# Gated keys on VectorE in two half-width steps from double-buffered gates, gated queries on GpSimd

## The diff under test

- POOL's `keys` is gone, and with it the semaphore "k" and the buffer use KK.
- The gates have two buffers. `SG(j, d)` is the old buffer for j % 5 odd and `rsn[d]` for j % 5 even. The sigmoid of an item waits for the gated keys of the item two back (semaphore "Km"), not for keys of the item before. The first retention copy waits for gated keys of item j - 2.
- `gated_keys` moves from POOL to DVE. It computes (SG - 1) * BB in two scalar_tensor_tensor instructions of 128x256 for each direction, 160 instructions in all. In slots with t % 10 from 2 to 4 direction 0 stands behind six steps of stage 2 and direction 1 at the end of the slot, behind the eighth step. The other slots have places of their own.
- `gated_queries` moves from DVE to POOL, one tensor_tensor of 128x512 for each direction, in the places where POOL had `gated_keys`. It waits for "ep" and the silu of q.
- The factor (1 - lb) is folded into ACT's second exponential as a bias ln(1 - lb). One logarithm of 16 columns in ACT's setup makes it. The sign is taken up by copying the values of HGRN2 items with scale -1.

```diff
@@ ScalarE, sigmoid
-                if p is not None:
-                    aw.wait_ge(s["k"], C("k", p + (d,)))
+                u = p if j % 5 == 0 else prev_hgrn.get(p)
+                if u is not None:
+                    aw.wait_ge(s["Km"], C("Km", u + (d,)))
...
-                ac.activation(out=SG[d], in_=pz[:, :], func=AF.Sigmoid).then_inc(s["pj_act"], 1)
+                ac.activation(out=SG(j, d), in_=pz[:, :], func=AF.Sigmoid).then_inc(s["pj_act"], 1)
@@ ScalarE, second exponential
-                ac.activation(out=BB[d], in_=BB[d], func=AF.Exp, scale=-1.0).then_inc(s["en"], 1)
+                aw.wait_ge(setup_act, 4)
+                ac.activation(out=BB[d], in_=BB[d], func=AF.Exp, scale=-1.0,
+                              bias=sm(O_LOML + gcols(l, d, item(j)[1]))).then_inc(s["en"], 1)
@@ VectorE
-            def gated_queries(l, t):
+            def gated_keys(l, t, d):
...
-                vw.wait_ge(s["pj_dve"], C("pj_dve", ("q", l, j)))
-                for d in range(2):
-                    vw.wait_ge(s["ep"], C("ep", (l, j, d)))
-                    ve.tensor_tensor(out=blk(Qm[d], b), in0=QSB[j % 2], in1=EP[d], op=ALU.mult).then_inc(s["Qm"], 1)
+                vw.wait_ge(s["en"], C("en", (l, j, d)))
+                for x in range(2):
+                    m = ve.scalar_tensor_tensor(out=c3(blk(Km[d], b))[:, :, x, :], in0=c3(SG(j, d))[:, :, x, :], scalar=1.0,
+                                                in1=BB[d][:, :, x, :], op0=ALU.subtract, op1=ALU.mult)
+                m.then_inc(s["Km"], 1)
@@ VectorE, slots with t % 10 from 2 to 4
-                    gated_queries(l, t)
                     chain_steps(l, t, 2, 0, 6)
+                    gated_keys(l, t, 0)
                     ada_tiles(l, t)
                     chain_steps(l, t, 2, 6, 7)
                     chain_steps(l, t, 2, 7, 8)
+                    gated_keys(l, t, 1)
@@ GpSimd
-            def gated_keys(l, t, dd):
+            def gated_queries(l, t, d):
...
-                    po.tensor_tensor(out=c3(blk(Km[d], b)), in0=c3(KK[d]), in1=BB[d], op=ALU.mult).then_inc(s["Km"], 1)
-            def keys(l, t, dd):
...
-                    po.tensor_scalar(out=KK[d], in0=SG[d], scalar1=sm(O_NOML + o_), scalar2=sm(O_OML + o_),
-                                     op0=ALU.mult, op1=ALU.add).then_inc(s["k"], 1)
+                gw_.wait_ge(s["pj_dve"], C("pj_dve", ("q", l, j)))
+                gw_.wait_ge(s["ep"], C("ep", (l, j, d)))
+                po.tensor_tensor(out=blk(Qm[d], b), in0=QSB[j % 2], in1=EP[d], op=ALU.mult).then_inc(s["Qm"], 1)
@@ GpSimd, slots with t % 10 from 2 to 4
-                    gated_keys(l, t, 0)
-                    gated_keys(l, t, 1)
+                    gated_queries(l, t, 0)
+                    gated_queries(l, t, 1)
                     state_copies(l, t, 3)
                     clamps(l, t, 1)
                     decay_sums(l, t, 2)
                     output_scale(l, t)
-                    keys(l, t, 0)
                     decay_sums(l, t, 3)
-                    keys(l, t, 1)
```

More of the change, by code:

```diff
@@ L56 @@
 O_OML = 224
-O_NOML = 240
+O_LOML = 240
 O_THR = 256
@@ L557, in count_events @@
                         for d in range(2):
-                            for s in ("cl", "ln", "k"):
+                            for s in ("cl", "ln"):
                                 C.add(s, (l, w.proj, d))
@@ L715, in rhf @@
             return RH[:, off:off + 2 * n].bitcast(F32)
-        SG = [rhf(20480 + d * 4164, TB) for d in range(2)]
+        SG0 = [rhf(20480 + d * 4164, TB) for d in range(2)]
         EP = [rhf(22560 + d * 4164, TB) for d in range(2)]
@@ L763, in build_program @@
         rsn = [sb("rsn%d_s" % i, [128, TB], F32) for i in range(2)]
-        KK = [rsn[d][:, :] for d in range(2)]
         tn_s = sb("tn_s", [128, 2 * TB], F32)
@@ L893, in states, with SG @@
             return U[stage][:, 0:n, :] if j % 5 % 2 == 0 else U[stage][:, n:0:-1, :]
+        def SG(j, d):
+            return SG0[d] if j % 5 % 2 == 1 else rsn[d][:, :]
         def n_chunks(kind):
@@ L1542, in values_out @@
                 pv = full(("v", l, j))
-                ac.activation(out=dst, in_=pv[:, :].rearrange("p (c k) -> p c k", k=128), func=AF.Copy).then_inc(s["pj_act"], 1)
+                ac.activation(out=dst, in_=pv[:, :].rearrange("p (c k) -> p c k", k=128), func=AF.Copy,
+                              scale=-1.0 if kind == 0 else 1.0).then_inc(s["pj_act"], 1)
             def stage_states(l, t, stage):
@@ L1637, in log_gates @@
                     aw.wait_ge(s["dd"], C("dd", p + (d,)))
-                ac.activation(out=LN[d], in_=c3(SG[d]), func=AF.Ln, scale=sm(O_OML + o_),
+                ac.activation(out=LN[d], in_=c3(SG(j, d)), func=AF.Ln, scale=sm(O_OML + o_),
                               bias=sm(O_LB + o_)).then_inc(s["ln"], 1)
@@ L1921, in squares_of @@
                     square(("n1", 0, i), kc)
+            aw.wait_ge(setup_dve, 10)
+            ac.activation(out=sm(O_LOML, 16), in_=sm(O_LOML, 16), func=AF.Ln).then_inc(setup_act, 1)
             squares_of(0)
@@ L2785, in clamps @@
                         po.memset(LNT[d][:, :, :, pad:pad + 1], 0.0).then_inc(own_pool, 1)
-                    po.tensor_scalar(out=SG[d], in0=SG[d], scalar1=1.0, scalar2=sm(O_THR + gcols(l, d, item(j)[1])),
+                    po.tensor_scalar(out=SG(j, d), in0=SG(j, d), scalar1=1.0, scalar2=sm(O_THR + gcols(l, d, item(j)[1])),
                                      op0=ALU.min, op1=ALU.max).then_inc(s["cl"], 1)
-            def gated_keys(l, t, dd):
+            def gated_queries(l, t, d):
                 j = Slot(t).hgrn_gate
```

72 lines of the change are left out of this document (32 added, 40 removed).

## What the kernel has to compute

```python
def hgrn_gate(z, lb):
    f = lb + (1.0 - lb) * jax.nn.sigmoid(z)
    logf = jnp.log(jnp.maximum(f, GATE_FLOOR))
    k = (1.0 - lb) * jax.nn.sigmoid(-z)
    return heads(logf, H_A), heads(k, H_A)
...
    bcum = jnp.cumsum(gc, axis=-2)
    diff = bcum[..., :, None, :] - bcum[..., None, :, :]
    A = jnp.sum(qc[..., :, None, :] * decay * kc[..., None, :, :], axis=-1)
    S = jnp.exp(b_last)[..., 0, :, None] * S + jnp.einsum("bhsd,bhsv->bhdv", kc * jnp.exp(b_last - bcum), vc)
```

## Baseline

| | us |
|---|---|
| median of 3 runs | 2599.21 |
| lowest and highest of the runs | 2597.99 and 2750.92 |
| profiled execution | 2606.87 |
| its span on the slowest core | 2605.8 |
| spans of the 8 cores | 2579.0 to 2605.8 |
| PE busy on that core | 2257.4 (87%) |
| DVE busy | 1396.5 (54%) |
| ACT busy | 1285.2 (49%) |
| POOL busy | 833.8 (32%) |

### One profiled run, no edit

How to read it: one execution, slowest core, us unless ns; L and a number is a source line. 1 busy time by engine, 2 the same in 40 slices (tenths; PEclk the granted TensorE clock), 3 DMA queues, 4 the chain that set the end, 5 groups by cost and what they waited for, 6 DMA issues and landing times.

```text
span 2605.8 us, 48553 instructions; the slowest of 8 cores (2579.0 to 2605.8 us)
## 1 busy us (share of the span) xinstructions
PE 2257.4 (87%) x15852; PEld 1174.5 (45%) x15852; DVE 1396.5 (54%) x2728; ACT 1285.2 (49%) x2112; POOL 833.8 (32%) x938
## 2 busy tenths in 40 slices
PE   2469788978599999999996979788869999999997
PEld 1235455545244444444444545545534444444443
DVE  3567888788414343434227888787852434243422
ACT  4657767687424333333327686767763323232321
POOL 0257868686210000000006687867631000000000
PEclk9689999999799999999999999999989999999999
DMA  8666564854565566665636747476136565655463
GB/s 246 128 98 113 102 117 84 142 94 83 150 194 177 178 204 189 196 190 155 184 100 122 121 83 125 83 134 105 45 126 212 176 188 192 198 190 179 153 186 121
DMA packets 139222, 381.81 MB, mean 147 GB/s; under 512 B 12576, under 2 KB 34592, under 8 KB 136544
## 3 DMA queue, kind: packets, MB, share of 16 engines
q1 hardware_dynamic: 111040, 299.25, 37.3%
q0 software_dynamic: 27936, 79.44, 20.4%
HBM read 421.64 MB, written 74.45 MB: 190 GB/s over the span
## 4 chain that ended last, share of the span: by engine, by line
PE 65%; DVE 9%; ACT 8%; issue 8%; DMA 7%; POOL 2%; SPq 0%; DVEq 0%; ACTq 0%; POOLq 0%
PE pj L1005 58%; DVE u_s L2116 3%; PE pj L1047 2%; DMA rr_s<-xT 2%; DMA o_cat<-och_s 2%; DMA rh_s<-ada_w 2%; ACT hT_s L1502 1%; DVE och_s L2197 1%; PE pO L1161 1%; ACT rh_s L1661 1%; POOL sgg_s L2823 1%; DMA tn_s<-ada_w 1%; PE pO L1150 1%; DVE rh_s L2183 1%; DVE am_s L2524 1%
## 5 line engine op out<-in xcount | busy, mean ns | idle before, releaser
L1005 PE MATMUL pj<-hT_s,rh_s 128*128 128x512 bf16 x3520 | 769.7, 381 | 16.3 <-ACT hT_s L1502 9.8
L1005 PEld LDWEIGHTS pj<-hT_s,rh_s 128*128 128x128 bf16 x3520 | 345.2, 98 | 435.9 <-issue 25.9
L2621 DVE TENSOR_TENSOR rh_s<-pj,u_s 128x512 bf16<-128x512 f32 x220 | 152.2, 692 | 566.9 <-PE pj L1005 502.1
L1005 PE MATMUL pj<-rh_s 128*128 128x512 bf16 x1760 | 382.8, 379 | 1.9 <-DVE rh_s L2621 1.9
L1960 ACT ACTIVATE u_s<-pj 128x512 f32<-128x512 f32 x220 | 130.8, 594 | 464.1 <-PE pj L1005 463.9
L1005 PEld LDWEIGHTS pj<-rh_s 128*128 128x128 bf16 x1760 | 172.1, 98 | 210.0 <-issue 2.8
L2116 DVE SCALAR_TENSOR_TENSOR u_s<-u_s,g_s,pP 128x128 f32<-128x128 f32 x624 | 214.0, 343 | 57.7 <-PE pP L1088 13.5
L1005 PE MATMUL pj<-hT_s,hw_s 128*128 128x512 bf16 x960 | 227.0, 386 | 12.8 <-ACT hT_s L1502 7.5
L1005 PE MATMUL pj<-hT_s,rr_s 128*128 128x512 bf16 x640 | 159.2, 396 | 5.4 <-ACT rh_s L1543 2.9
L1005 PE MATMUL pj<-hT_s,gw_s 128*128 128x512 bf16 x640 | 157.8, 391 | 5.4 <-DVE rh_s L2214 2.5
L2538 DVE SCALAR_TENSOR_TENSOR rr_s<-pj,small_s,rr_s 128x512 f32<-128x512 f32 x96 | 72.1, 751 | 157.8 <-PE pj L1005 157.8
(11 more groups left out here) (191 smaller groups left out, 3581.5 us busy)
## 6 DMA issues: line engine op xcount, KB each, us to landing
rh_s<-w_up_b SPq DMA_DIRECT2D x220, 512.0 KB, 3.9
rh_s<-w_down_b SPq DMA_DIRECT2D x80, 704.0 KB, 4.3
w_up_b<-w_up POOLq DMA_DIRECT2D x44, 512.0 KB, 6.9
tn_s<-ada_w POOLq DMA_DIRECT2D x80, 256.0 KB, 5.7
rh_s<-w_out_b SPq DMA_DIRECT2D x40, 512.0 KB, 4.3
rr_s<-xT SPq DMA_DIRECT2D x8, 2048.0 KB, 15.0
ro_s<-rope SPq DMA_DIRECT2D x32, 512.0 KB, 6.2
w_down_b<-w_down POOLq DMA_DIRECT2D x16, 704.0 KB, 8.9
```

The costliest lines, as they stand in the source:

```text
L1005: i = pe.matmul(po[:, :], lhsT=w[:, kc, :], rhs=src[:, kc, :], start=(kc == 0), stop=(kc == nk - 1))
L2621: ve.tensor_tensor(out=act[:, j, :], in0=pu[:, :], in1=gate[j % 2], op=ALU.mult).then_inc(s["pj_dve"], 1)
```

## Expected

Chains of waits round four engines in the gating slots bound the mixer phase. Heads at +5.3 (layer 0) and +1.3 (layer 1) plus slot 11 gave +30.4 on 2606.9, less 7.7: 2630 us, range 2562 to 2670.

## On the chip

New time over old: 1.0229, so slower.

The changed kernel took **2657.05 us** (median of 4 runs, 2654.67 to 2666.40) against 2600.02 before: ratio **1.0229**, 95% interval 1.0198 to 1.0260, 57 us slower by the medians and 60 by the ratio. The forecast was 2630 with a range of 2562 to 2670. The direction and the range held; the loss was nearly twice as large as forecast. Some executions of every kernel showed one die at a lower clock and were some per cent longer; all ratios here leave them out.

A forecast was written before the change was run, and what follows sets the result against it.

The forecast's parts named there:

- What bounds the kernel: Mixer phase: no engine is full; each slot ends by a chain of waits round four engines, and gating slots decide.
- Part 1: Slots 13 and 14: ACT's sigmoid no longer waits for POOL's keys, gaining 2.1 of 2.46 us each.
- the prediction's rest: Sigmoid in slots 13 and 14: another wait, the clamp's, ends last; gain 0.5 not 2.1, 2656 us, chance 0.05.
- Part 2: Slot 12 on DVE: without the queries ahead of it, the last chain starts 1.0 us earlier.
- Part 3: DVE's path: four half-width steps at 0.33 us each in a queue add 1.3 us per slot (1.04 to 2.4).
- Part 4: Gated keys on DVE: POOL's output scale blocks direction 0 about 1.0 us, L2745 blocks direction 1's second half 1.65.
- Rival 1: Second half of direction 1: DVE keeps the ports, 53 us less, 2577 us; chance 0.25.
- Rival 2: Gated keys on DVE: no block at either direction, 2545 us, 2.1% faster; chance 0.13.
- the term of slot 15: Slot 15: second direction behind the last chain step, no gate gain; +2.0 us (0.7 to 3.1) in layer 0, 0 in layer 1.
- Rival 3: Slots 12 to 14: cold TensorE at L1047 and projections, 1.6 us later in 24 slots, 2668 us; chance 0.15.

The follow-up runs named there:

- e5: The kernel before with keys gone, gates double-buffered and 1 - lb folded, but gated keys kept on GpSimd and gated queries on VectorE; ratio 0.9853.
- e1: The changed kernel with gated-key direction 1 first and direction 0 last in layer 0's slots 12 to 14; ratio 1.0172 to the kernel before.
- e2: The changed kernel with each direction of gated keys as one 128x512 tensor_tensor on VectorE, gate taken as sigmoid(-z); ratio 1.0041 to the kernel before.
- e4: The changed kernel with TensorE's transposes behind the projection, stage 3 products and output gate in slots with t % 10 = 5; ratio 1.0189 to the kernel before.

## Review

### Why the prediction was right or wrong, point by point

**What bounds the kernel: right.** The slots' ends, not an engine's busy time, set the length, and the loss is in the gating slots.

**Part 1, the gates' second buffer: wrong.** (The 2.46 us of the earlier trace rows stand in slot 14; slot 13 had 2.74.) The prediction said that the new wait "is for gated keys of the item two back, done a slot earlier, so it costs nothing". They are done a slot earlier by count, but at the very end of it: L2265 of slot 12 ends at 431.07 and the sigmoid of slot 13 follows at 431.15 after 3.70 us of waiting. The wait of 2.1 us that was to go from slots 13 and 14 did not go. These slots came out at 16.3 at full clock, 0.5 to 0.8 more than before, close to the forecast 0.4; as the wait stayed, that nearness is luck. e5, where GpSimd makes the gated keys in the middle of a slot, shows what freeing the gates is worth together with the fold and the end of POOL's keys: 38 us, not separated further. In the changed kernel mending that wait alone (e1) moved slots 13 and 14 by 0.3 at full clock, since the step behind the sigmoid waits for L2208, and that for DVE's own queue. The time of the prediction's rest, 2656, came near the measured 2657 by luck too: its cause was the clamp, and what the sigmoid waited for was the gated keys.

**Part 2, the chain starts 1.0 us earlier: right at full clock.** In slot t = 32 it started 8.56 after L2208, 8.6 forecast. In the slot that was walked it started 10.85 after it. DVE was ready; the product came late, since TensorE ran its first 8 matmuls at the lower clock. The wait for L2208 ahead of them was the same in both, 2.31 and 2.32.

**Part 3, the price of a half: right in size** where nothing blocks it: a pair in slot 15 took 0.75, 0.33 to the start of the second and 0.42 for it, as forecast.

**Part 4, the two blocks: right in place and size.** Forecast 0.66 + 1.0 = 1.66 for direction 0 and 0.33 + 1.65 + 0.33 = 2.31 for direction 1; measured 1.84 and 2.45. The two requests were further apart than the walk had them: in slot 14 POOL's came at 463.43 and the second half, which took 2.12, at 463.54. There the first half of direction 0 took 1.50 (1.4 forecast) and the second of direction 1 took 2.12 (2 forecast). Rival 1, DVE keeping the ports, did not come; e2, where DVE does keep them, gained 49 us, near the 53 of the rival, though partly by the clock. Rival 2, no block at either place, did not come either.

**The sum: the term of slot 15 and the clock were missed.** At full clock slot 12 of layer 0 is 2.6 longer than before (2.5 forecast) and slots 13 and 14 are 0.5 to 0.8 longer (0.4). The largest error is slot 15. It was put at +2.0 (0.7 to 3.1) for layer 0 and measured +7.0 to +7.7 in its last three heads, some 16 us more in all. The step that failed is the one who waits for the moved instruction: ScalarE and DVE were followed, TensorE was not. In slot 15 its transposes stand ahead of a projection, and in layer 0 they need just the direction that DVE makes last. e1 and e4 together show some 3 to 4 us of it to be that wait. The projection behind the transposes was cold (3.49 to 3.62) wherever the trace has it; in e2, where it ran cold in some slots and not in others, that made 1.6 us (20.5 against 18.9). The rest was not separated. Slot 11 of layer 0 lost 2.0, not 0.5, and no run shows why. Two errors went the other way. The gating slots of layer 0's first head lost nothing, where the sum has 5.8 us for them, and layer 1 was forecast at +7 and came out at +2.5. So the measured time lies nearer to the forecast than the terms do.

**Rival 3, a cold TensorE: it came beside the forecast, in another place.** The clock of the mixer stretch did fall, 0.96 to 0.90. The place was wrong: the values' 32 matmuls (L1050) were slow (over 2.5 us) in 9 of 40 groups after and 14 of 40 before, but the projections' groups of 8 were slow in 21 of 189 against 6 of 189. In slots 12 to 14 the traces show the price. Against the lengths at full clock, 16.07 and 16.27, core 4 lost 4.7 us in its slots 12 and 5.1 in its slots 13 and 14 of layer 0, about 10 in all. With an estimated 1.6 for each slot 15, taken from e2, that makes 15, in line with the 16.4 us that TensorE was busy longer in this stretch. So about a third of the 44 us of layer 0 goes with the clock. What made it fall is not shown; it fell with the halves and came back with the full width.

How the parts of the change add up, by differences of measured ratios on 2600 us: the buffer, the fold and the end of POOL's keys -38 (e5), the exchange of engines in full width +49 (e2 less e5), the cut into halves +49 (e2 to the change). The exchange is 98 in all, and less the 38 this is the 60 of the whole; as the parts are differences of the same ratios this must come out and proves nothing further.

### What to carry to other kernels

Before moving an instruction to another engine's queue, list every engine that waits for its result and what stands behind that wait in each queue; a second buffer frees nothing if the step that empties it has moved to the end of the slot. Do not cut a step with two SBUF operands in two while the other of VectorE and GpSimd has an instruction waiting: it gets in between. Compare the clock slot by slot, not as a mean over a stretch: the same slot with the same order was 16.07 or 18.35 long by it. When a change is a bundle, its parts can have opposite signs: here the buffer, the fold and the end of POOL's keys made 38 us, and the exchange of engines that came with them lost 98.
